# RG-LRU recurrence by tiles of 128 channels instead of 256, with feature products two tiles ahead, and another order of the weight slabs

## The diff under test

- The recurrence steps (`conv`, `gate`, `sig`, `decay`, `scan`) work on one tile of 128 channels; there are 16 of them. The kv features keep the slabs `u`; the recurrence's features come in slabs `f` (0.5 MB, 128 channels by 1024 rows), two for each tile.
- Features run two tiles ahead: `f(c+2)` surrounds the gates of tile c. The tiles 0 and 1 are multiplied ahead of the attention, into PSUM banks 6 and 7.
- No `g_mla` slab stands ahead of the attention any more; under scores, probabilities, latents and values the fill comes in fours. Some of the fill is left for the steps of the last two tiles.
- `scale` (PSUM times the token's norm) is a job of its own, and the scan's result is copied to `hl` and multiplied by the gate in a separate job `hl`.
- The softplus and the rotary angles are computed at `x_spread` and `q_out`. The first two tiles of x are loaded one by one, and ScalarE runs one small activation at the start.
- `places_of` grants places by dates: 2 more half-megabyte places under `sg_mla`, `z` in the recurrence, 2 under `sgT` for a time, and `h2` in two halves.

```diff
+    def f(c, j):
+        return [("f", c, j)]
+
     def one(what, first, last):
         return [(what, 0, j) for j in range(first, last)]
     def do(what, i=0, j=0):
         return [(what, i, j)]
-    fill = one("g_mla", 3, KD) + do("g_mla_out") + one("g_lru", 0, KD) + do("g_lru_out") + one("m_mla", 0, 4) + do("g_lru_turn") + one("m_mla", 4, KD) + do("m_mla_out")
+    fill = one("g_mla", 0, KD) + do("g_mla_out") + one("g_lru", 0, KD) + do("g_lru_out") + one("m_mla", 0, KD) + do("m_mla_out")
     fill += one("o_mla", 0, KD) + do("o_mla_out") + one("m_lru", 0, KD) + do("m_lru_out")
     def more(n):
...
                 break
         return out
...
+    order = u(0, 0) + u(1, 0) + u(0, 1) + u(1, 1) + one("q", 0, 1) + u(0, 2) + do("x_sum") + one("q", 1, 2) + u(1, 2) + do("x_spread") + one("q", 2, 4) + do("q_out")
+    order += u(0, 3) + do("kv_out", 0) + do("q_turn") + u(1, 3) + do("kv_out", 1) + do("q_sum") + do("kr") + do("kv_sum")
+    order += one("nope", 0, 2) + do("kv_spread") + do("kr_turn") + one("nope", 2, 4) + do("nope_out") + f(0, 0) + do("nope_turn") + do("kv_turn") + f(0, 1)
+    order += one("rope", 0, 2) + do("rope_out") + do("wk", 0, 0) + do("wk", 0, 1) + f(1, 0) + do("qa_turn", 0) + do("rope_turn") + f(1, 1)
+
+    order += do("scores", 0) + more(4) + do("p_turn", 0) + more(4) + do("latent", 0) + more(4) + do("wv", 0, 0) + do("wv", 0, 1) + more(4)
+    order += do("wk", 1, 0) + do("gated", 0) + more(1) + do("o_turn", 0) + more(1) + do("wk", 1, 1) + more(2) + do("qa_turn", 1) + more(1)
+    order += do("scores", 1) + more(4) + do("p_turn", 1) + more(3) + do("latent", 1) + do("scale", 0) + do("conv", 0) + more(3)
+    order += do("wv", 1, 0) + do("wv", 1, 1) + do("gated", 1) + do("xc", 0) + more(1) + f(2, 0) + do("o_turn", 1) + do("g_lru_turn")
+
+    for c in range(KD - 4):
+        order += (f(c + 2, 0) if c else []) + do("gate", c) + do("sig", c) + do("scale", c + 1) + more(2) + do("decay", c) + do("conv", c + 1)
+        order += f(c + 2, 1) + do("scan", c) + do("xc", c + 1) + more(1) + (do("hl", c - 1) + one("o_lru", c - 1, c) if c else [])
+
+    c = KD - 4
+    order += f(c + 2, 0) + do("gate", c) + do("sig", c) + do("scale", c + 1) + more(1) + do("decay", c) + do("conv", c + 1)
+    order += f(c + 2, 1) + do("scan", c) + do("xc", c + 1) + more(1) + do("hl", c - 1) + one("o_lru", c - 1, c)
+    order += do("gate", c + 1) + do("sig", c + 1) + do("scale", c + 2) + more(1) + do("decay", c + 1) + do("conv", c + 2)
+    order += f(c + 3, 0) + do("scan", c + 1) + do("xc", c + 2) + more(1) + do("hl", c) + one("o_lru", c, c + 1)
+    order += do("gate", c + 2) + do("sig", c + 2) + more(1) + do("decay", c + 2) + f(c + 3, 1) + do("scan", c + 2)
+    order += do("scale", c + 3) + do("conv", c + 3) + do("xc", c + 3) + more(3) + do("hl", c + 1) + one("o_lru", c + 1, c + 2)
+    order += do("gate", c + 3) + do("sig", c + 3) + do("hl", c + 2) + one("o_lru", c + 2, c + 3) + do("decay", c + 3) + do("scan", c + 3) + more(KD)
+    order += do("hl", c + 3) + one("o_lru", c + 3, c + 4) + do("merge") + one("ple", 0, KP) + do("merge_turn") + do("ple_out")
...
+    grant(AT_RING, 2 * RING_PLACES, -1)
+    grant(AT_KV + 2 * G, 6, at[("q", 0, 1)], following(("kv_turn", 0, 0)))
+    grant(AT_SGT, 2, at[("f", 1, 1)], following(("g_lru_turn", 0, 0)))
+    grant(AT_KV, 10, at[("wv", 1, 1)])
+    grant(AT_SG, 2, at[("gate", 0, 0)])
+    grant(0, KD // 2, at[("f", KD - 1, 0)])
+    grant(KD // 2 * G, KD // 2, at[("f", KD - 1, 1)])
...
+    recurrence = at[("f", 2, 0)]
     split_slabs = [s for s, key in enumerate(slabs) if key[0] in SPLIT]
     split_no = {slabs[s]: n for n, s in enumerate(split_slabs)}
-    split_due = {}
+    split_due, due = {}, 0
     for n, s in enumerate(split_slabs[AHEAD:], AHEAD):
-        split_due.setdefault(slabs[max(split_slabs[n - AHEAD], s - AHEAD_SLABS)], []).append(n)
-    u_slabs = [s for s in split_slabs if slabs[s][0] == "u"]
+        due = max(due, split_slabs[n - AHEAD], s - (7 if s > recurrence else 4))
+        split_due.setdefault(slabs[due], []).append(n)
...
+        F_BANK = [6, 7] + [c % 2 for c in range(2, KD)]
...
-            def conv_start(p):
-                if p:
-                    act.wait_ge(xc_free, p)
-                for t in range(2):
-                    c = 2 * p + t
-                    act.wait_ge(u_scaled, c + 1)
-                    act.activation(xc[:, t], ud[:, t], ACT.Identity, bias=vec[:, V_CB + c:V_CB + c + 1],
-                                   scale=vec[:, V_CW + 3 * KD + c:V_CW + 3 * KD + c + 1]).then_inc(xc_started, 1)
-            def xc_high(p):
-                act.wait_ge(conv_done, p + 1)
-                if p:
-                    act.wait_ge(lru_done, p)
+            def conv_start(c):
+
+                if c:
+                    act.wait_ge(xc_free, c)
+                act.wait_ge(u_scaled, c + 1)
+                act.activation(xc[:], ud[:], ACT.Identity, bias=vec[:, V_CB + c:V_CB + c + 1],
+                               scale=vec[:, V_CW + 3 * KD + c:V_CW + 3 * KD + c + 1]).then_inc(xc_started, 1)
+
+            def xc_high(c):
+                act.wait_ge(conv_done, c + 1)
                 act.activation(xchi[:], xc[:], ACT.Copy).then_inc(xc_hi, 1)
-            def sigmoids(p, t):
-                c, bank = 2 * p + t, 2 * (p % 2)
-                act.wait_ge(slab_used, used("gate", p, t))
-                act.activation(rr[:, t], ps[:, bank], ACT.Sigmoid, bias=vec[:, V_BRG + c:V_BRG + c + 1]).then_inc(ri_ready, 1)
-                act.activation(ii[:, t], ps[:, bank + 1], ACT.Sigmoid, bias=vec[:, V_BIG + c:V_BIG + c + 1]).then_inc(ri_ready, 1)
-                if t:
-                    act.wait_ge(ri_ready, 4 * p + 4)
-                    act.sem_inc(pair_free, 1)
-            def decay(p):
-                if p == 0:
+            def sigmoids(c):
+                if c:
+                    act.wait_ge(lru_done, c)
+                act.wait_ge(slab_used, used("gate", c, 0))
+                act.activation(rr[:], ps[:, 2], ACT.Sigmoid, bias=vec[:, V_BRG + c:V_BRG + c + 1]).then_inc(ri_ready, 1)
+                act.activation(ii[:], ps[:, 3], ACT.Sigmoid, bias=vec[:, V_BIG + c:V_BIG + c + 1]).then_inc(ri_ready, 1)
+
+            def decay(c):
+
+                if c == 0:
                     act.wait_ge(sp_ready, 1)
-                for t in range(2):
-                    c = 2 * p + t
-                    step(act.activation(mult[:, t], rr[:, t], ACT.Tanh, scale=sp8[:, c:c + 1]), wait=t == 1)
-                for t in range(2):
-                    c = 2 * p + t
-                    step(act.activation(rr[:, t], rr[:, t], ACT.Exp, scale=nsp8[:, c:c + 1]), wait=t == 1)
+                act.wait_ge(ri_ready, 2 * c + 2)
+                step(act.activation(mult[:], rr[:], ACT.Tanh, scale=sp8[:, c:c + 1]))
+                step(act.activation(rr[:], rr[:], ACT.Exp, scale=nsp8[:, c:c + 1]))
                 act.activation(asq[:], rr[:], ACT.Square).then_inc(decay_ready, 1)
-            def spread(p):
-                act.wait_ge(spread_ready, p + 1)
+            def spread(c):
...
+                    act.wait_ge(sp_asked, 1)
+                    act.activation(spt[:, 1], spt[:, 0], ACT.Exp, scale=-1.0).then_inc(sp_exp, 1)
+                    act.wait_ge(angle_ready, 1)
+                    act.activation(sin[:], tab[:, 0], ACT.Sin).then_inc(sin_ready, 1)
+                    act.activation(cos[:], tab[:, 0], ACT.Sin, scale=0.5).then_inc(sin_ready, 1)
...
-            def conv(p):
-                dve.wait_ge(slab_used, used("u", p, 3))
-                for t in range(2):
-                    dve.tensor_tensor(ud[:, t], ps[:, 2 * (p % 2) + t], rs[:], ALU.mult).then_inc(u_scaled, 1)
-                dve.wait_ge(u_scaled, 2 * p + 2)
-                for t in range(2):
-                    c = 2 * p + t
-                    dve.wait_ge(xc_started, c + 1)
-                    for late in range(1, CONV_K):
-                        col = V_CW + (CONV_K - 1 - late) * KD + c
-                        step(dve.scalar_tensor_tensor(xc[:, t, late:], ud[:, t, 0:S - late], vec[:, col:col + 1], xc[:, t, late:],
-                                                      ALU.mult, ALU.add))
+            def scale(c):
+                dve.wait_ge(slab_used, used("f", c, 1))
+                dve.tensor_tensor(ud[:], ps[:, F_BANK[c]], rs[:], ALU.mult).then_inc(u_scaled, 1)
+
+            def conv(c):
+                dve.wait_ge(u_scaled, c + 1)
+                dve.wait_ge(xc_started, c + 1)
+                for late in range(1, CONV_K):
+                    col = V_CW + (CONV_K - 1 - late) * KD + c
+                    step(dve.scalar_tensor_tensor(xc[:, late:], ud[:, 0:S - late], vec[:, col:col + 1], xc[:, late:], ALU.mult, ALU.add))
                 dve.sem_inc(conv_done, 1)
-            def xc_low(p):
-                dve.wait_ge(xc_hi, p + 1)
+            def xc_low(c):
+                dve.wait_ge(xc_hi, c + 1)
```

(148 more changed lines are left out.)

113 lines of the change are left out of this document (48 added, 65 removed).

## What the kernel has to compute

```python
h = rms_norm(x, attn_norm)
q_lat, kv_lat, k_rope_raw, g_mla, u_lru, g_lru, m_mla, m_lru = split(h @ w_in)
y_mla = mla_branch(...)            # 16 heads, chunk-causal; (o * silu(g_mla)) @ w_o_mla
xc = causal_dwconv(u_lru, conv_w, conv_b)                  # 4 taps over time
r = sigmoid(xc @ w_rg + b_rg); i = sigmoid(xc @ w_ig + b_ig)   # 16 blocks of 128 channels
log_a = -8 * r * softplus(-lam); a = exp(log_a)
hs = scan(a, sqrt(-expm1(2 * log_a)) * i * xc)             # hs[t] = a[t]*hs[t-1] + b[t]
y_lru = (hs * silu(g_lru)) @ w_o_lru
x = x + (sigmoid(m_mla) * y_mla + sigmoid(m_lru) * y_lru) @ w_out
x = x + (p @ w_ple) * sigmoid(rms_norm(x, ple_norm) @ w_ple_gate)
out = rms_norm(x, final_norm)
```

## Where the time went without the edit

| | before |
|---|---|
| median of 3 runs | 692.97 us (691.56 to 693.47) |
| the profiled execution | 693.17 us |
| its span, slowest core (3) | 691.4 us |
| spans of the eight cores | 675.7 to 691.4 us |
| granted TensorE clock, core 3 | 0.955 |
| TensorE matmul busy | 618.2 us (89%) |
| weight load, VectorE, ScalarE busy | 365.3, 260.7, 232.6 us |
| HBM read | 184.80 MB, 268 GB/s over the span |

### Profiler output for the unedited kernel

The page is one execution under the profiler, slowest core; times in us unless marked ns, Lnnn a source line. Parts: engine busy times, 40 slices in busy tenths (PEclk is TensorE's granted clock), DMA queues, the critical chain, the costliest instruction groups (busy, mean ns, idle before and its releaser), DMA issues.

```text
span 691.4 us, 6877 instructions; the slowest of 8 cores (675.7 to 691.4 us)
## 1 busy us (share of the span) xinstructions
PE 618.2 (89%) x2828; PEld 365.3 (53%) x2828; DVE 260.7 (38%) x402; ACT 232.6 (34%) x302; POOL 1.4 (0%) x7
## 2 busy tenths in 40 slices
PE   2998699889797998999999999999999998449994
PEld 2876365346542666466656657475656564214332
DVE  4570714523302221125181553628281635340112
ACT  4550411334002121212551635454552536520011
POOL 0000000000000000000000000000000000000000
PEclk9999798999899999899999999999999999769998
DMA  8939853995559776999859395775757799979991
GB/s 244 297 128 308 309 174 118 320 343 230 220 191 327 273 273 217 316 335 348 312 199 379 131 355 206 264 299 199 256 198 289 257 323 343 375 267 327 357 395 46
DMA packets 32239, 185.78 MB, mean 269 GB/s; under 512 B 3856, under 2 KB 6288, under 8 KB 13264
## 3 DMA queue, kind: packets, MB, share of 16 engines
q1 hardware_dynamic: 31824, 184.16, 76.6%
q10 hardware_dynamic: 384, 1.18, 0.5%
HBM read 184.80 MB, written 0.52 MB: 268 GB/s over the span
## 4 chain that ended last, share of the span: by engine, by line
PE 69%; DMA 12%; DVE 10%; ACT 5%; SPq 2%; issue 1%; DVEq 0%; ACTq 0%
PE ps L945 67%; DMA raw_ring<-in_slab_u 7%; DVE xc L631 3%; DMA raw_ring<-in_slab_g_mla 2%; DMA raw_ring<-in_slab_g_lru 2%; SPq L333 1%; DMA raw_ring<-in_slab_wk 1%; DVE lo_ring L598 1%; PE ps L952 1%; SPq L326 1%; DVE ii L658 1%; ACT xc L401 1%; DVE ud L624 1%; ACT sqx L392 0%; ACT whi L374 0%
## 5 line engine op out<-in xcount | busy, mean ns | idle before, releaser
L945 PE MATMUL ps<-h,whi 128*128 128x512 f32 x640 | 202.7, 398 | 16.0 <-DVE lo_ring L598 14.4
L945 PEld LDWEIGHTS ps<-h,whi 128*128 128x128 f32 x640 | 119.6, 190 | 58.7 <-DVE lo_ring L598 17.0
L945 PE MATMUL ps<-raw_ring,hown 128*64 128x512 f32 (+1 forms) x424 | 102.7, 625 | 7.1 <-DMA raw_ring<-in_slab_g_mla 3.9
L945 PE MATMUL ps<-h,lo_ring 128*128 128x512 f32 x192 | 75.5, 393 | 0.0
L945 PEld LDWEIGHTS ps<-raw_ring,hown 128*64 128x64 f32 x424 | 29.8, 146 | 63.6 <-issue 50.0
L945 PE MATMUL ps<-h,lo_late 128*128 128x512 f32 x128 | 49.8, 389 | 0.0
L641 DVE TENSOR_TENSOR ii<-ii,xc 128x512 f32<-128x512 f32 x16 | 11.1, 692 | 100.4 <-ACT ii L414 100.4
L598 DVE TENSOR_TENSOR lo_ring<-raw_ring,whi 128x1024 fp32r<-128x1024 f32 x24 | 29.3, 1223 | 50.1 <-ACT whi L374 49.5
L413 ACT ACTIVATE rr<-ps,vec 128x512 f32<-128x512 f32 x16 | 11.0, 688 | 93.1 <-PE ps L945 93.1
L374 ACT ACTIVATE whi<-raw_ring 128x1024 fp32r<-128x1024 f32 x24 | 25.2, 1050 | 50.6 <-DMA raw_ring<-in_slab_u 50.6
L945 PEld LDWEIGHTS ps<-h,lo_ring 128*128 128x128 f32 x192 | 36.6, 191 | 8.0
(11 more groups left out here) (235 smaller groups left out, 757.2 us busy)
## 6 DMA issues: line engine op xcount, KB each, us to landing
raw_ring<-in_slab_g_lru SPq DMA_DIRECT2D x16, 1024.0 KB, 11.9
raw_ring<-in_slab_g_mla SPq DMA_DIRECT2D x15, 1024.0 KB, 12.9
raw_ring<-in_slab_u SPq DMA_DIRECT2D x24, 512.0 KB, 8.8
raw_ring<-in_slab_m_mla SPq DMA_DIRECT2D x10, 1024.0 KB, 11.5
raw_ring<-in_slab_o_mla SPq DMA_DIRECT2D x9, 1024.0 KB, 7.5
raw_late<-in_slab_u SPq DMA_DIRECT2D x16, 512.0 KB, 9.7
raw_late<-in_slab_o_lru SPq DMA_DIRECT2D x8, 1024.0 KB, 9.1
raw_ring<-in_slab_m_lru SPq DMA_DIRECT2D x8, 1024.0 KB, 7.4
```

The costliest lines, as they stand in the source:

```text
L945: return pe.matmul(o, l, r, start=start, stop=stop, skip_group_check=True)
```

## Expected

The prediction took TensorE to bound the kernel (618 us of matmul in 691). Gains of 15 to 18 us after the last features and 8 to 10 earlier, together 25, less about 5 for DMA, gave 673 us, range 662 to 686.

## Measured

New time over old: 1.0591, so slower.

The changed kernel takes 733.12 us (median of 5 runs, 732.69 to 734.31), against 692.97 before: 1.0591 of the time before, 95% interval 1.057 to 1.0612. It is 40 us slower, where 673 us was forecast. The profiled execution spans 731.1 us on its slowest core (1), with a granted clock of 0.942 on that core. In some executions of some kernels one die ran at a lower granted clock; the times given are medians of the other executions.

A forecast was written before the change was run, and what follows sets the result against it.

The forecast's parts named there:

- The step that failed: In each tile of the recurrence: doubling the ScalarE and VectorE steps costs little while a tile has some 25 us.
- the way to the other side: In each of 16 tiles: TensorE stalls a few microseconds, time near 700 us; chance of slower by over 0.3%: 0.07.
- The gain ahead of the recurrence: Ahead of and inside the attention: closing most waits for q and probabilities, and some for slabs, saves 8 to 10 us.
- The gain after the last features: After the last features: smaller steps and about eight own-token slabs close 15 to 18 us of TensorE's waits.
- the last pair's stall: After the last features: TensorE waits 20.5 us for the scan's result and convolved features, as the pair's steps are dependent.
- the loss to the DMA: From 560 to 675 us: TensorE catches up with the full DMA's output slabs, giving back about 5 us.

## Looking back

### Why the prediction was wrong

The prediction said 673 us, 20 less than before, with a chance of 0.9 on faster. The kernel became 40 us slower.

**The step that failed** said that doubling the ScalarE and VectorE steps has little cost while a tile has some 25 us of TensorE work. It set a sum of work against a period and did not look at the distance between the two ends of one wait. The sum itself was no obstacle, though the 25 us was too high: with nothing in TensorE's way a tile took 19.9 us, in which ScalarE was busy for 11.3 and VectorE for 10.0. The wait was the trouble. In the kernel before, the multiply of the scan's result by the gate was the last operation of the scan step; the change makes it a step of its own (`hl`) and lists it behind the next tile's scan. Within a tile TensorE comes to the product that needs it (the slab of `o_lru`) 11.1 us after the gate's last product; the scan's result, of the tile before, had been there for a whole period of 24 us, but the multiply, of 0.22 us, stands in VectorE's queue behind the next tile's chain of 13.8 us. So TensorE waits 2.7 us or more in each tile but the last, 48.0 us in 15 waits.

With that one operation moved ahead of the next tile's gate, and nothing else changed, the kernel took 676.98 us in place of 733.12, its waits for the result were 0.4 us, and a tile took 19.9 us in place of 24.5. That place in VectorE's queue is the main cause of the slowdown. Between the end of the attention and the last feature product the two kernels ran the same 1168 matmul records, in 335.2 us and in 275.6: of the difference of 59.6 us, 37.1 are idle time of TensorE and 22.5 are slower products; behind that stretch some 3 us came back. Leaving VectorE's order alone and taking the slab 5.5 us later on TensorE, in the eleven tiles where features follow it, gave 686.5 us. So the fault is the order of the two queues against each other, and not the smaller tile: a tile of 128 channels has enough products to cover its chain.

The queue explains why 0.22 us can cost so much. The Trainium skill, "PSUM — Partial Sum Buffer", section "Engine vs sequencer instructions", states that the queues of ScalarE and VectorE are strictly first in, first out. By that rule the trace agrees: the operand was copied at 433.71 us, and the multiply ran at 459.15, after everything listed ahead of it, though VectorE sat idle for 12.0 us in between.

**The clock added some 20 us to the waits.** The prediction named a stall of a few microseconds in each of the tiles as the way to the other side, on ScalarE's rounds of functions or on late slabs of weights, with a time near 700 us and 0.07 as the chance of a slower kernel. The stall in each tile was the one that came; its reason was neither of the two. ScalarE's rounds are part of the chain ahead of the multiply, but with them left as they are and only the multiply moved the stall was gone. And the price was short by half: 27 us over the forecast where the misplaced multiply cost 56. Behind 13 of the 15 waits the next slab of 8 records ran at the lower clock level for all or most of its time, typically 3.4 us in place of 1.9, 20 us in all. With the decay's Exp replaced by a Tanh, which takes a table load of 1.28 us out of the chain ahead of the result, the waits fell from 48.0 to 30.0 us and those slabs from 51 to 39 us, and the time to 706.4. The Trainium skill, "TensorE: Matmul & The Clock Gate", section "HAM oscillation — how this bites in real kernels", describes loops in which each wait lets the clock fall, so that the next products begin at the lower level, once in each turn. The trace agrees behind 13 of 15 waits, with records of about 1.06 us against 0.59; behind the other two, both of 2.7 us, the slab kept the upper level.

**The gain ahead of the recurrence was right in kind, and the forecast was half its size.** The prediction put 8 to 10 us on the waits for q (6.2 us) and for the probabilities (3.7 us). Both waits are gone, and at the end of the attention the kernel is about 21 us ahead (82 records more, 2.4 us earlier). TensorE is idle for 27.0 us up to there in place of 38.7, which makes 12 of the 21; the granted clock was also higher, 0.97 against 0.94 over that stretch, which the prediction left out and which may account for the rest. No run took this part of the change by itself, so which of its edits brought how much is not shown.

**The gain after the last features came, and was given back in full.** The prediction expected 15 to 18 us from the last pair's stall, filled with eight slabs at 1.6 us (such a slab takes 1.9), and some 5 back to the DMA. With the multiply moved, the stall of 20.5 us is down to 0.4 us on the scan's result and 1.5 us that the profile puts on nothing, and in its place TensorE waits 22.9 us for the slabs of `out` and `ple_gate`, at 337 to 347 GB/s with the DMA full. The size of that term was 23, not 5. Also, 4 more slabs are left for behind the last features. The tail so takes 123.2 us against 112.9 before, 10 us longer: TensorE is busy for 88.7 us in place of 82.8, and idle for 34.5 in place of 30.1. So of the 27 us by which that kernel reaches its last features earlier (551.6 against 578.5 us), 17 are left at the end. That the DMA's rate is the limit there is read from the trace; no run tried the tail with fewer bytes.

The prediction's 673 us is 4 us from what the design gives with the multiply in the right place, but that is luck: two terms were each too small, the gain ahead of the recurrence (21 us, not 8 to 10) and the loss to the DMA (23, not 5), and their errors nearly cancel.

### What to carry to other kernels

When one list orders several in-order queues, check each pair of a result and its use: how much work stands on the consumer's queue between them, and what stands ahead of the producer on its own queue, however small the producer is. A short operation whose operands are long ready belongs ahead of the next long chain. And price a repeated stall of TensorE at the stall plus the products behind it at the lower clock: here 3.2 us of wait cost 4.6 on average.

Before taking a step out of a chain to test it, look whether the engine that follows was idle for it: the square root's table load had a fully busy VectorE beside it, and without it the kernel took 733.8 us, as long as with it; the same load ahead of the Exp was worth 27 us.

### What the runs showed of the hardware

- TensorE's clock fell behind short waits and came back within a few microseconds: behind 13 of 15 waits of 2.7 to 5.3 us the 8 records of a slab took 3.0 to 3.7 us in place of 1.9, and where features followed, they were soon at 0.39 us each again. Two waits of 2.7 us had no such effect. Behind all nine waits of 1.45 us, with the Exp's table load gone, the slab took 1.94 us.
- A switch of ScalarE's table cost 1.28 us each time, and the activation began right after it (a load at 449.07 us, its Exp at 450.37).
- With its DMA engines busy all the time one core took in 329 to 347 GB/s in the 20 us stretches of the output products, while all eight cores ran: a slab of 1 MB in about 3.1 us (an estimate from 340 GB/s). TensorE needs 1.9 us for such a slab.
